# The weight matrices laid out by groups of 128 long rows, in a transformer layer on eight cores

### What does this kernel compute?

```python
mod = silu(cond) @ w_ada + b_ada                  # shift1, scale1, gate1, shift2, scale2, gate2
h = rmsnorm(x, g_pre_mix) * (1 + sc1) + sh1
u, va, q, k, v, ga, gb = split(h @ w_in)          # 1024 x 6144
a = chunk_gmlp(gelu(u), rmsnorm(gelu(va), g_sgu), w_s, b_s)
b = rmsnorm(diff_attention(rope(q), concat(ctx_k, rope(k)), concat(ctx_v, v), lam), g_subln) * (1 - lam_init)
mix = (sigmoid(ga) * (a @ w_a) + sigmoid(gb) * (b @ w_b)) @ w_o
x = x + g1 * rmsnorm(mix, g_post_mix)
h = rmsnorm(x, g_pre_ffn) * (1 + sc2) + sh2
a, g = split(h @ w_up)                            # 1024 x 5632
x = x + g2 * rmsnorm((gelu(depthwise_conv3(a)) * g) @ w_down, g_post_ffn)
```

### Which lines change?

Every weight matrix is laid out on the host so that the 128 partitions of a group of 512 columns are 128 consecutive rows of 4096 values (2048 for w_a, and fewer for the last third of w_down): row p of group g holds, for each chunk k of 128 input rows, the 512 values of input row 128 k + p. A casting DMA of a group then reads one piece of 16 KB for each partition, where it read 8 pieces of 2 KB before. The two column blocks of a w_up group (256 columns each, pieces of 1 KB) are joined on the host, so that such a group is one DMA and not two. Element values, destinations, the order of issue and what waits for what stay as they were.

```diff
-    w_ada = din("w_ada", [D, 6 * D])
+    w_ada = din("w_ada", [12 * 128, 4096])
-    w_in = din("w_in", [D, 6 * D])
+    w_in = din("w_in", [12 * 128, 4096])
-    w_a = din("w_a", [512, D])
-    w_b = din("w_b", [D, D])
-    w_o = din("w_o", [D, D])
-    w_up = din("w_up", [D, 2 * DFF])
+    w_a = din("w_a", [2 * 128, 2048])
+    w_b = din("w_b", [2 * 128, 4096])
+    w_o = din("w_o", [2 * 128, 4096])
+    w_up = din("w_up", [11 * 128, 4096])
-    w_down = din("w_down", [DFF, D])
+    w_down = din("w_down", [2 * 128, NFC * 512])
     groups = {}
     glist = []
 
-    def add_group(key, srcs, nkc, ncols):
+    def add_group(key, src, nkc, ncols):
         groups[key] = (len(glist), nkc, ncols)
-        glist.append((key, srcs, nkc, ncols))
-
-    for g in range(12):
-        add_group(("in", g), [(w_in[:, g * 512:(g + 1) * 512], 0)], 8, 512)
-    for g in range(2):
-        add_group(("wa", g), [(w_a[:, g * 512:(g + 1) * 512], 0)], 4, 512)
-    for g in range(2):
-        add_group(("wb", g), [(w_b[:, g * 512:(g + 1) * 512], 0)], 8, 512)
-    for g in range(2):
-        add_group(("wo", g), [(w_o[:, g * 512:(g + 1) * 512], 0)], 8, 512)
-    for i in range(11):
-        add_group(("upp", i), [(w_up[:, i * 256:(i + 1) * 256], 0), (w_up[:, DFF + i * 256:DFF + (i + 1) * 256], 256)], 8, 512)
+        glist.append((key, src, nkc, ncols))
+
+    for name, w, ng, nkc in (("in", w_in, 12, 8), ("wa", w_a, 2, 4), ("wb", w_b, 2, 8), ("wo", w_o, 2, 8), ("upp", w_up, 11, 8)):
+        for g in range(ng):
+            add_group((name, g), w[g * 128:(g + 1) * 128, :], nkc, 512)
     for k in range(2):
         for q in range(3):
             nch = 8 if q < 2 else 6
-            add_group(("dn", 3 * k + q), [(w_down[q * 1024:q * 1024 + nch * 128, k * 512:(k + 1) * 512], 0)], nch, 512)
+            add_group(("dn", 3 * k + q), w_down[k * 128:(k + 1) * 128, q * 4096:q * 4096 + nch * 512], nch, 512)
     NG = len(glist)
     Wscr = nc.dram_tensor("Wscr", [NG, 128, 4096], BF16, kind="Internal").ap()
     conv_sem = {k: "conv%d" % (0 if i < 2 else 1 if i < 6 else 2 if i < 9 else 3 if i < 12 else 4 + (i - 12) // 5) for i, k in enumerate(conv_order)}
     conv_end = {"cvk": 96}
     for k in conv_order:
-        conv_end[conv_sem[k]] = conv_end.get(conv_sem[k], 0) + 16 * len(glist[groups[k][0]][1])
+        conv_end[conv_sem[k]] = conv_end.get(conv_sem[k], 0) + 16
 
 
         def convert(key):
             gi, nkc, ncols = groups[key]
-            for src, off in glist[gi][1]:
-                e.dma_start(out=Wscr[gi, :, 0:nkc * ncols].rearrange("p (k n) -> p k n", n=ncols)[:, :, off:off + src.shape[1]],
-                            in_=src.rearrange("(k p) n -> p k n", p=128)).then_inc(sem[conv_sem[key]], 16)
+            e.dma_start(out=Wscr[gi, :, 0:nkc * ncols], in_=glist[gi][1]).then_inc(sem[conv_sem[key]], 16)
 
         def ada(g):
             if g >= 4:
                 w.wait_ge("p_ada", g - 3)
                 w.wait_ge("p_gate", {4: 0, 5: 0, 6: 0, 7: 0, 8: 2, 9: 4, 10: 4, 11: 4}[g])
-            e.dma_start(out=adab[g % 4].rearrange("p (k n) -> p k n", n=512),
-                        in_=w_ada[:, g * 512:(g + 1) * 512].rearrange("(k p) n -> p k n", p=128)).then_inc(sem["ad%d" % (g % 4)], 16)
+            e.dma_start(out=adab[g % 4], in_=w_ada[g * 128:(g + 1) * 128, :]).then_inc(sem["ad%d" % (g % 4)], 16)
 
         left = list(conv_order)
 
             ada(g)
         e.memset(ap=KV[:, NH * NT * 130:2 * NH * NT * 130], constant=1.0).then_inc(sem["pm"], 1)
         for g in range(4):
-            e.dma_start(out=ring[g][:, :].rearrange("p (k n) -> p k n", n=512),
-                        in_=glist[groups["in", 4 + g][0]][1][0][0].rearrange("(k p) n -> p k n", p=128)).then_inc(sem["s1w%d" % g], 16)
+            e.dma_start(out=ring[g][:, :], in_=glist[groups["in", 4 + g][0]][1]).then_inc(sem["s1w%d" % g], 16)
         w.wait_ge("pm", 3)
         for g in range(2):
-            e.dma_start(out=wq[g], in_=glist[groups["in", 2 + g][0]][1][0][0].rearrange("(k p) n -> p k n", p=128)).then_inc(sem["nqw"], 16)
+            e.dma_start(out=wq[g].rearrange("p k n -> p (k n)"), in_=glist[groups["in", 2 + g][0]][1]).then_inc(sem["nqw"], 16)
         e.memset(ap=bo[2][:, 0:64], constant=0.0).then_inc(sem["pm"], 1)
         norms(NT)
         for g in range(4, 8):
         w_in0[:, base:base + 1024] = w_in0[:, base + cols]
     cache_kp = np.ascontiguousarray(cache_k.reshape(cache_k.shape[0], -1, 512, 1024)[..., cols])
     C, Sg = _rope_tables()
+
+    def by_group(w, n):
+        k = w.shape[0] // 128
+        return np.ascontiguousarray(w.reshape(k, 128, n, 512).transpose(2, 1, 0, 3)).reshape(n * 128, k * 512)
+
+    w_upg = f(w_up)[0].reshape(D, 2, 11, 256).transpose(0, 2, 1, 3).reshape(D, 11 * 512)
     shared = {
-        "w_ada": f(w_ada)[0], "b_adaF": _fm(f(b_ada)[0], 48), "b_ada": f(b_ada)[0],
+        "w_ada": by_group(f(w_ada)[0], 12), "b_adaF": _fm(f(b_ada)[0], 48), "b_ada": f(b_ada)[0],
-        "w_in": w_in0,
+        "w_in": by_group(w_in0, 12),
-        "w_a": f(w_a)[0], "w_b": f(w_b)[0], "w_o": f(w_o)[0], "w_up": f(w_up)[0],
+        "w_a": by_group(f(w_a)[0], 2), "w_b": by_group(f(w_b)[0], 2), "w_o": by_group(f(w_o)[0], 2), "w_up": by_group(w_upg, 11),
-        "w_down": f(w_down)[0],
+        "w_down": by_group(f(w_down)[0], 2),
         "ident": np.eye(128).astype(ml_dtypes.bfloat16),
     }
     in_maps = []
```

### What does the profiler show before the change?

One profiled execution on the slowest core, in us unless ns is written; L12 is line 12 of the kernel. 1 busy time (PEld: TensorE's weight loads), 2 busy tenths in 40 slices (PEclk: granted clock), 3 DMA queues, 4 the chain that ended last, 5 costly groups with the idle time before them and its releaser, 6 DMA issues.

```text
span 3092.1 us, 67788 instructions; the slowest of 8 cores (3063.0 to 3092.1 us)
## 1 busy us (share of the span) xinstructions
PE 2706.6 (88%) x23626; PEld 1501.2 (49%) x23626; DVE 1399.3 (45%) x3401; ACT 1794.5 (58%) x2632; POOL 545.2 (18%) x1082
## 2 busy tenths in 40 slices
PE   1798998898369999998999997999998999996998
PEld 1344544443235556545555544555654555553443
DVE  1454625546235552354552254554234555234654
ACT  2233425443228887638888736888754888753222
POOL 3333413223120010130000121000013111001111
PEclk9899999999579999999999999999999999998999
DMA  9999799897992232651332462233364224234453
GB/s 184 195 193 219 169 251 198 214 221 169 229 217 95 97 135 90 192 203 62 108 119 93 146 225 91 96 108 107 101 230 149 81 98 140 94 120 174 150 202 115
DMA packets 183980, 469.99 MB, mean 152 GB/s; under 512 B 18488, under 2 KB 103256, under 8 KB 159840
## 3 DMA queue, kind: packets, MB, share of 16 engines
q1 hardware_dynamic: 120176, 415.85, 42.1%
q0 software_dynamic: 63472, 49.81, 13.0%
HBM read 447.09 MB, written 88.77 MB: 173 GB/s over the span
## 4 chain that ended last, share of the span: by engine, by line
PE 68%; issue 8%; DVE 6%; ACT 5%; DMA 5%; SPq 4%; POOL 3%; another core or an unknown queue 1%; DVEq 0%; POOLq 0%; ACTq 0%
PE B L694 15%; PE B L766 10%; PE S L678 9%; PE B L383 7%; PE S L383 7%; PE B L841 5%; PE S L389 4%; PE B L389 4%; ACT pTf L1056 3%; PE S L766 2%; DMA h2f<-w_ada 2%; DMA ring<-Wscr 1%; SPq L2149 1%; POOL st L1862 1%; PE B L823 1%
## 5 line engine op out<-in xcount | busy, mean ns | idle before, releaser
L1056 ACT ACTIVATE pTf<-S 128x1024 bf16<-128x1024 f32 x1184 | 1145.9, 1024 | 184.4 <-PE S L678 182.5
L694 PE MATMUL B<-KV,pTf 128*128 128x129 bf16 x9216 | 636.5, 222 | 0.9 <-DVE ovt L1563 0.5
L694 PEld LDWEIGHTS B<-KV,pTf 128*128 128x128 bf16 x9216 | 535.9, 98 | 125.6 <-issue 125.5
L766 PE MATMUL B<-h2f,ring 128*128 128x512 bf16 x1760 | 443.8, 382 | 22.9 <-DVE z L1708 21.4
L678 PE MATMUL S<-qT,KV 64*128 64x256 bf16 x4608 | 384.4, 276 | 86.4 <-ACT pTf L1056 69.7
L1860 POOL TENSOR_SCALAR st<-st 128x1 f32<-128x1 f32 x348 | 88.5, 254 | 1458.3 <-DVE ovt L1486 1124.8
L678 PEld LDWEIGHTS S<-qT,KV 64*128 64x128 bf16 x4608 | 164.7, 95 | 365.9 <-issue 341.5
L766 PEld LDWEIGHTS B<-h2f,ring 128*128 128x128 bf16 x1760 | 158.1, 98 | 156.0 <-issue 27.0
L383 PE MATMUL B<-hT,ring 128*128 128x512 bf16 (+1 forms) x1000 | 222.8, 376 | 10.2 <-DMA ring<-Wscr 9.1
L1862 POOL TENSOR_TENSOR st<-st,mhalf 128x1 f32<-128x1 f32 x348 | 222.2, 639 | 52.2 <-POOL st L1860 1.1
L383 PE MATMUL S<-hT,ring 128*128 128x512 bf16 (+1 forms) x888 | 191.6, 374 | 6.8 <-ACT hT L960 6.8
(11 more groups left out here) (243 smaller groups left out, 3255.2 us busy)
## 6 DMA issues: line engine op xcount, KB each, us to landing
ring<-Wscr SPq DMA_DIRECT2D x180, 1024.0 KB, 6.7
KV<-Vscr SPq DMA_DIRECT2D x96, 390.0 KB, 4.0
KV<-Kscr SPq DMA_DIRECT2D x96, 384.0 KB, 3.3
xb<-xs SPq DMA_DIRECT2D x66, 512.0 KB, 11.3
X1scr<-xb SPq DMA_DIRECT2D x24, 512.0 KB, 10.2
xb<-X1scr SPq DMA_DIRECT2D x24, 512.0 KB, 7.0
Wscr<-w_up POOLq DMA_DIRECT2D x22, 512.0 KB, 22.9
Vscr<-KV SPq DMA_DIRECT2D x9, 1040.0 KB, 24.3
```

The lines of the kernel that those rows point to most:

```text
L694: j = e.matmul(out=PB[4 + s][:, mm * 129:(mm + 1) * 129], lhsT=pT[(a0 + i) % 4][:, mm, kt * Tq + s * 128:kt * Tq + s * 128 + 128], rhs=V, ...
L766: i = e.matmul(out=out, lhsT=wv[:, kc, col * 128:(col + 1) * 128], rhs=src[:, kc], start=(kc == 0), stop=(kc == 7))
L1056: e.activation(out=pT[x % 4][:, :, 0:2 * Tq], in_=S[x % 2][:, :].rearrange("p (m c) -> p m c", m=2)[:, :, 0:2 * Tq], func=AF.Exp, scale=0. ...
```

### How long did it take before?

| | before |
|---|---|
| median of three runs | 3094.36 us |
| the profiled execution, its own time | 3094.02 us |
| its span (slowest core, core 4) | 3092.1 us |
| spans of the eight cores | 3063.0 to 3092.1 us |
| PE busy | 2706.6 us (88%) |
| ACT, DVE, POOL busy | 58%, 45%, 18% |
| PE share of the chain that ended last | 68% |
| software queue (q0) | 63472 packets, 49.81 MB, 13.0% of 16 engines |
| hardware queue (q1) | 120176 packets, 415.85 MB, 42.1% |

### What happened to the run time?

The edit cost 1.0% of the run time.

| | before | with the change |
|---|---|---|
| median, six runs each on one chip | 3098.51 us | 3130.1 us |
| ratio of the two, 95% interval | | 1.010 (1.0067 to 1.0133) |
| the profiled execution, its own time | 3094.02 us | 3119.56 us |
| its span, slowest core | 3092.1 us (core 4) | 3117.7 us (core 5) |
| mean span of the eight cores | 3080.0 us | 3102.8 us |

The forecast was 3036 us; the kernel became 1% slower.

A forecast was written before the change was run, and what follows sets the result against it. The prediction took the DMA engines as the tight resource until about 640 us and PE as setting the pace after 900 us. From 3094 us, minus 36, 20 and 8, plus 6, gave 3036 us, range 2992 to 3084.

The forecast's parts named there:

- POOL's 30 us stall on a full software queue goes: Neighbour tile: with 128 pieces an issue the queue should never fill, so POOL's 30.36 us wait on an issue disappears.
- That is worth 36 us, 33 of the wait and 3 of the clock behind it: Neighbour tile: ending the wait behind which PE idled 35.70 us gains 33 us, plus 3 from the clock.
- Larger turns for the casts cost 6 us in waits for x and ring loads: Waits for x and for ring loads behind long pieces give back 6 us of the gains.
- Of the 36 us of w_ada waits 20 are won, and 8 more up to 640 us: At the start w_ada lands earlier, winning 20 of 36 us; lighter contention up to 640 us brings another 8.
- Casts cost 10 to 20% less engine time: Casting queue up to 640 us: bytes already cost nearly what they must, so only 10 to 20% off casting time.
- After 900 us no casting DMA is left and PE sets the pace: After 900 us all casting DMAs are finished and PE sets the pace; no size given.
- The strongest way to the slower side, x tiles late in each stage, 3165 us: Long packets hold engines; x tiles land about 18 us later in four stages: about 3165 us, slower's chance 0.05.

### Why was the prediction wrong?

The main cause, as the runs show it: around the neighbour tile the 16 DMA engines are full, PE waits there for weight loads into the ring buffers, which come on the hardware queue, and the packets of the two queues come one for one while both have work (620 and 622 in 60 us with the change). Longer cast packets therefore let more cast work go ahead of the loads. Before the change a cast packet took 0.09 us, and by the end of PE's last wait for a ring load only 27.5 us of casts (time of all 16 engines) had been done; 28.1 us more ran in the tail that follows, where PE first computes for some 30 us and then waits 10.7 us for one more transfer. With the change a cast packet takes 1.07 us, 52.2 us of casts go ahead of PE's loads and 5.3 us are left for the tail. The stretch from the beginning of PE's wait in the neighbour tile to the first latent attention grew from 118.9 to 139.8 us, and that attention began 24.6 us later; the mean span grew by 22.8 us.

Three runs bear this out. With w_up and w_down alone put back to short pieces the loss went (3089.72 and 3094.39 us against 3098 to 3101 before the change on the same chip). With their pieces at 2 KB but no stall on POOL the ratio to the kernel before was 0.9996 (0.998 to 1.0012) and the stretch 125.3 us; with pieces of 4 KB and the same order of issue the kernel was 1.1% slower and the stretch was 149.5 us. So with the same burst of casts the length of the pieces decides. The burst may cost something as well: with the two roots simply put ahead of the casts in the old kernel, where POOL still blocks at the fourth w_down cast, the stretch was 111.1 us, 14 us shorter than with all casts asked for at once in 2 KB pieces. The w_up pieces differ between these two (1 and 2 KB), and no run took that apart.

The Trainium skill, in "DMA: Bandwidth & Descriptors", section "Queues, rings and completion order", has each engine go round the queues a packet at a time. By that rule the share of a queue goes with the length of its packets, and the counts of packets here agree. How many descriptors make a packet no run here shows.

Step by step:

- *POOL's 30 us stall on a full software queue goes.* Right: POOL issued five casts in 2.79 us, and PE's wait behind it fell from 33.8 to 5.9 us on the mean of the cores.
- *That is worth 36 us, 33 of the wait and 3 of the clock behind it.* This is one of the two steps that failed. In the old kernel, with the two roots simply put ahead of the casts, PE's wait for them fell by the same 28 us and the kernel won 0.4% (ratio 0.9944 to 0.9976), about 12 us, with the stretch 7.8 us shorter. The stall ran beside the next limit, the loads through full DMA engines. I had read PE's idle 35.70 us as a cost without asking what would have ended last without it; PE's next waits were for ring loads, and the two queues' packets took 104% of the engines' time. The 3 us had no row behind them, and the low clock only moved: on the slowest core the granted clock from 825 to 870 us was 0.74 before and 0.54 with the change.
- *Larger turns for the casts cost 6 us in waits for x and ring loads.* This is the other step that failed, and the larger: the mechanism was named, but its size was wrong. Ring waits in the neighbour tile rose by 57 us, and another 11 us of waits for weight loads came near 610 us. Of the 57, the stall's end alone brings some 20 (18.2 to 37.8 us with the roots put ahead), and the wait of 10.7 us before the attention went. I priced the change of turns by feeling. The hardware packets that run before PE's last ring wait ends (some 3300) times the cast packet's time over 16 would have given the whole backlog.
- *Of the 36 us of w_ada waits 20 are won, and 8 more up to 640 us.* Those waits went, but x came late: PE's first work moved from 28.9 to 75.4 us and the first projection from 71.3 to 95.4 us, a loss of 24 us where I had a gain of 20. The stages after it won that back and more: near 400 us the cores were 8.2 us ahead. The ring wait near 610 us took it again.
- *Casts cost 10 to 20% less engine time.* At the lower edge early and less later. Between 0 and 640 us 1 MB of cast output took 7.8 us of all engines before (45.0% of 640 us over 36.90 MB) and 7.1 us after (41.6%, 37.75 MB), 10% less. In the neighbour tile it was 8.7 and 8.3 us, 4% less.
- *After 900 us no casting DMA is left and PE sets the pace.* Casts of the kernel before ran to about 940 us, but the loss hardly changed after the first latent attention (24.6 us there, 22.8 us in the mean span).
- *The strongest way to the slower side, x tiles late in each stage, 3165 us.* x was late at the start only: from 130 to 480 us PE's waits for normalised x fell from 16.8 to 6.7 us on the mean of the cores. The loss came from ring loads instead.

Open: the stretch with 4 KB pieces is 10 us longer than with 16 KB ones, while the losses of time (1.1% and 1.0%) do not differ beyond the noise. With 4 KB pieces the loads' own packets took longer too (0.27 against 0.21 us), and the tail was short of casts in both; no run took this apart. The kernel with 2 KB pieces also reads them from rows that lie apart, where the 4 KB ones lie almost side by side; that this matters was not tried, and the packet counts need no such cause. The stretch is read from one profiled execution of each kernel, and the kernel before was profiled on one chip while the experiments ran on others, so a few us between two stretches show nothing; nor does the stretch give the whole time. With w_down alone in long pieces it was 137.5 us, nearly that of the change, and the kernel lost only 0.44%. Three comparisons (w_down put back alone, w_up and w_down put back, 4 KB pieces) rest on two times each.

### What carries over to other kernels?

Before taking away a stall, name what ends last without it: if the DMA engines are full there, the idle time only moves. Where an urgent queue and a patient one share engines as here, the patient one's packet length sets how much of it goes ahead. The number of urgent packets waited for, times the patient packet's time, over the 16 engines, is a floor for that, up to the patient queue's whole backlog (29 us worked out and 29.9 measured with 2 KB pieces; 18 and 27.5 in the kernel before, where the urgent queue was at times nearly empty). So short pieces for casts that nobody needs yet can be the faster choice. Count packets of each queue in the stretch, not only their share of time.

### What did the runs show of the hardware?

- The two queues' packets alternate almost exactly while both have work: in 60 us 620 and 622 with the change, 2698 and 2702 with 2 KB pieces, 2017 and 2014 with 4 KB pieces.
- Eight times longer pieces saved a casting DMA only 4 to 10% of engine time per byte. 1 MB of bf16 output cost 8.3 to 8.7 us in the neighbour tile, where the hardware queue's plain copies cost 3.4 to 3.6 us a MB.
- Where a w_up group lies in one run of addresses on both sides, the DMA made packets longer than a row of 8 KB: 10.19 MB in 471 packets from 500 to 780 us, 21.6 KB each.
- While long cast packets filled the engines, single issues on SP took 12.87 and 15.05 us, where the same ones took 0.43 us before.
- The software queue took some 7 x 1024 short pieces without a wait (two w_up groups in four DMAs and three w_down groups before the change; two w_up and five w_down groups with 2 KB pieces and w_up's two halves joined); before the change POOL blocked at the next group.
